# Second norm of a decoder layer: first token products placed ahead of the second half's sums, value weights split on ScalarE and VectorE

## The chip, the cores and the metric

One Trainium2 chip, 8 NeuronCores, one launch of one program on all of them. Each core has TensorE (PE), VectorE (DVE), ScalarE (ACT), GpSimd (POOL) and SyncE (SP, which here only issues transfers). The metric is the device time in microseconds of the slowest core. There is no transfer between cores: every core computes the first feed-forward block for all 512 tokens, and the rest of the layer for its own 64 tokens.

## What is computed

One decoder layer on `x` (512 tokens, 1024 features), float32:

```
h = x + 1/2 * gate1 * SwiGLU_1(adaLN(RMSNorm(x)))
n = modulate(rmsnorm(h, g_mix), sh2, sc2)          # the second norm
proj = n @ w_in                                    # q, k, v of two mixers, an indexer
y_A = stick_breaking_attention(...)                # 8 heads
y_B = dsa_attention(...)                           # top-128 keys by an indexer, ALiBi
h = h + gate2 * ((sig(n Wg_A) * y_A + sig(n Wg_B) * y_B) @ W_out)
h = h + 1/2 * gate3 * SwiGLU_2(adaLN(RMSNorm(h)))
```

`rmsnorm` divides each token by the root of the mean of its squares; `modulate` multiplies by `1 + scale` and adds `shift`. The change lies around the second norm and the first two products with `n`.

## The kernel before, in words

Features lie on the partitions in `KD` = 8 tiles of 128, tokens along the free dimension. To reach the wanted precision each product is made of three TensorE passes on operands split in a high part (rounded to fp32r) and a low part (the remainder): high by high, high by low, low by high. A weight tile is split by ScalarE, which writes the high part, and by another engine, which subtracts it and writes the low part.

**Stages.** (1) The vectors for the modulation, the first norm and the up products of the first feed-forward block. (2) Its down products, in units of two of the 22 hidden tiles; `W2_ORDER` = [4, 5, 6, 0, 1, 2, 3, 7] is the order of the eight output tiles, and output tile m gathers in PSUM bank m. The last two units are done by halves of the tokens (`th` = 0, then 1), so that the second norm of half 0 runs beside the last down products of half 1. (3) The second norm, its products with the key, value and indexer columns (`x_products`, weights `V_X`) and with the first half of the values' columns (`values(0, ...)`, weights `V_V0`), then the core's own queries. (4) Attention, gates, projections. (5) The second feed-forward block for 64 tokens, whose weights stream in through ring slots.

**The order of the work.** Each engine has one program written out by hand, and engines meet only at semaphores. Of the second norm:

- VectorE: `residual(o, th)` (L816) adds down tile o of half th to `h` and raises `h1`. `rstd_of(th)` (L821) inverts the root, `norm_x(m, th)` (L827) makes the scaled tile `nx`, `norm_lo(m, th)` (L833) makes the low part and raises `n1_lo`. Six of half 1's residuals stand inside the loop over m of half 0.
- ScalarE: `square1(th, o)` (L545) squares `h`, `std_of(th)` (L549) takes the root of the sum, `norm_hi(m, th)` (L554) makes the high part. Then it splits weights: `hi(hu)` (L533) writes the high part of half unit hu; `his(v)` does both halves of unit v. `his(V_V0)` stands between `std_of(1)` and half 1's `norm_hi`.
- GpSimd: `add_squares(th)` (L429) adds five squared tiles to the first, `ssq`. Then `lo(2)` and `lo(3)` (L421) make the low parts of `V_V0`; then come masks (L439 to L457), of which only `memset` at the end waits for TensorE, and then the low parts of the other split weights.
- TensorE: `norm_sum(th)` (L1153, L1155, L1157) sums `ssq` and the two last squares over the partitions into bank 4. Half 0's stands after the second down tile of half 1. After the last down tile come `norm_sum(1)`, `x_products(0)` (bank 1), `values(0, 0)` (bank 5), `x_products(1)` (bank 2), `values(0, 1)` (bank 6). In a trace the products of `x_products` and `values` are L1187, L1188 and L1189; `x_products` reads `x_hi` and is 200 columns wide, `values` reads `w_hi` and is 256 wide. `x_products(th)` waits at feature tile k for `n1_lo` of tile k; `values(0, 0)` waits for the low parts of `V_V0` by `lo_ready`.
- SyncE: `load(v)` (L339) fills ring slots in order. From unit `V_V1` on it waits on `w_used`, which TensorE raises when it has done with a half unit.

Of the kernel before, what the change touches and what calls it, by code (L numbers as in the profile page):

```python
# [16 lines left out]
F32 = mybir.dt.float32  # L17
# [3 lines left out]
ALU = mybir.AluOpType  # L21
# [6 lines left out]
KD = D // P  # L28
# [27 lines left out]
V_X, V_V0, V_QI, V_QS, V_QD, V_K, V_V1 = 0, 1, 2, 4, 6, 8, 10  # L56
# [10 lines left out]
for v in range(V_END):  # L67
    k = ORDER.pop(0)
# [5 lines left out]
SPLITS = [0, 1, 2, 3] + list(range(2 * V_K, 2 * V_V1 + 2))  # L74
# [17 lines left out]
def half_tokens(th):  # L92
    return slice(th * HALF, (th + 1) * HALF)


def layer_kernel(nc, columns, xT, ada_head, ada_rest, first_up, up1, down1, xw, gate_bias, stream, out):
    ctx = ExitStack()
    with ctx:
# [13 lines left out]
        def sem(name):  # L112
            return ctx.enter_context(nc.semaphore(name))
# [130 lines left out]
        h1, sq1, ssq1, sum1, std1, rstd1 = (sem(v) for v in ("h1", "sq1", "ssq1", "sum1", "std1", "rstd1"))  # L244
# [1 line left out]
        own_n_done, own_h_done = sem("own_n_done"), sem("own_h_done")  # L246

        ring_in = [sem(f"ring_in{i}") for i in range(SLOTS)]
        hu_hi, hu_lo, w_used = sem("hu_hi"), sem("hu_lo"), sem("w_used")
        staged, q_turned, bias_in = sem("staged"), sem("q_turned"), sem("bias_in")  # L250

        x_tile, wi_done = sem("x_tile"), sem("wi_done")
# [24 lines left out]


        def lo_ready(hu):
            return hu_lo, SPLITS.index(hu) + 1  # L280

        def arrived(hu):
            k = SLOT_OF[hu // 2]
# [18 lines left out]
        def half_columns(hu):  # L302
            n = XW * KD // 2 if hu < 2 else HALF_SLOT
            return slice(hu % 2 * n, hu % 2 * n + n)

        def raw_half(hu):
            return ring[SLOT_OF[hu // 2]][:, half_columns(hu)]

        def hi_half(hu):
            if hu < 2:  # L310
                return x_hi[hu][:]
            return split_hi[hu // 2][:, hu % 2 * HALF_SLOT:(hu % 2 + 1) * HALF_SLOT]

        def lo_half(hu):

            return ring_lo[SLOT_OF[hu // 2]][:, half_columns(hu)]
# [59 lines left out]
        def _(pool):  # L376
# [42 lines left out]
            def lo(hu):  # L419
                pool.wait_ge(hu_hi, SPLITS.index(hu) + 1)  # L420
                g.tensor_tensor(lo_half(hu), raw_half(hu), hi_half(hu).bitcast(F32), ALU.subtract).then_inc(hu_lo, 1)  # L421

            def add_squares(th):
                tok = half_tokens(th)
                for o in range(1, ADDED + 1):
                    pool.wait_ge(sq1, th * KD + o + 1)
                    if o >= 2:
                        pool.wait_ge(ssq1, ADDED * th + o - 1)
                    g.tensor_tensor(ssq[:, tok], ssq[:, tok], nt[:, o % 2, tok], ALU.add).then_inc(ssq1, 1)  # L429
# [2 lines left out]
            lo(1)  # L432
            add_squares(0)
            add_squares(1)
            lo(2)
            lo(3)

            pool.wait_ge(down_tiles, 2 * KD)
            g.iota(penalty[:], pattern=[[-1, S]], base=OWN0, channel_multiplier=1,  # L439
# [23 lines left out]
        def _(act):  # L463
# [61 lines left out]
            def hi(hu):  # L525
                act.wait_ge(*arrived(hu))
                if hu < 2:
                    act.wait_ge(ada_sum, ADA_TILES)
                elif hu // 2 == V_V1:
                    act.wait_ge(w_used, 2 * V_V0 + 2)  # L530
                else:
                    act.wait_ge(*used(UNITS1 - 1))
                a.activation(hi_half(hu), raw_half(hu), ACT.Copy).then_inc(hu_hi, 1)  # L533

            def his(v):
                hi(2 * v)
                hi(2 * v + 1)

            def square1(th, o):
                tok = half_tokens(th)  # L540
                act.wait_ge(h1, th * KD + o + 1)
                if o >= 3:
                    act.wait_ge(ssq1, ADDED * th + o - 2)
                dst = ssq[:, tok] if o == 0 else nt[:, o % 2, tok]
                a.activation(dst, h[:, W2_ORDER[o], tok], ACT.Square).then_inc(sq1, 1)  # L545

            def std_of(th):
                act.wait_ge(sum1, th + 1)
                a.activation(ssq[:, half_tokens(th)], ps[:, 4, half_tokens(th)], ACT.Sqrt, bias=eps[:]).then_inc(std1, 1)  # L549

            def norm_hi(m, th):
                act.wait_ge(nx1, KD * th + m + 1)
                tok = half_tokens(th)
                a.activation(n_hi[:, m, tok], nx[:, m, tok], ACT.Identity, bias=mod[:, 24 + m:25 + m]).then_inc(n1_hi, 1)  # L554
# [8 lines left out]
            std_of(0)  # L563
            for m in range(KD):
                norm_hi(m, 0)
                if m in (1, 2, 3, 4, 6, 7):
                    square1(1, {1: 2, 2: 3, 3: 4, 4: 5, 6: 6, 7: 7}[m])
            std_of(1)
            his(V_V0)
            for m in range(KD):  # L570
                norm_hi(m, 1)
            his(V_K)
# [112 lines left out]
            for c in range(2):  # L685
                m = slice(4 * c, 4 * c + 4)
# [18 lines left out]
        def _(dve):  # L705
            v = nc.vector
# [106 lines left out]
            def residual(o, th):  # L813
                m, tok = W2_ORDER[o], half_tokens(th)
                dve.wait_ge(down_tiles, KD * th + o + 1)
                v.scalar_tensor_tensor(out=h[:, m, tok], in0=ps[:, m, tok], scalar=half_gate[:, 0, m:m + 1],  # L816
                                       in1=h[:, m, tok], op0=ALU.mult, op1=ALU.add).then_inc(h1, 1)

            def rstd_of(th):
                dve.wait_ge(std1, th + 1)  # L820
                v.reciprocal(ssq[:, half_tokens(th)], ssq[:, half_tokens(th)]).then_inc(rstd1, 1)  # L821

            def norm_x(m, th):
                tok = half_tokens(th)
                if m == 0:
                    dve.wait_ge(rstd1, th + 1)
                v.scalar_tensor_tensor(out=nx[:, m, tok], in0=h[:, m, tok], scalar=nscale[:, 1, m:m + 1], in1=ssq[:, tok],  # L827
                                       op0=ALU.mult, op1=ALU.mult).then_inc(nx1, 1)

            def norm_lo(m, th):  # L830
                tok = half_tokens(th)
                dve.wait_ge(n1_hi, KD * th + m + 1)
                v.scalar_tensor_tensor(out=n_lo[:, m, tok], in0=nx[:, m, tok], scalar=mod[:, 24 + m:25 + m],  # L833
                                       in1=n_hi[:, m, tok].bitcast(F32), op0=ALU.add, op1=ALU.subtract).then_inc(n1_lo, 1)
# [9 lines left out]
            for m in range(KD):  # L844
                if m in (0, 1, 2, 3, 5, 6):
                    residual({0: 2, 1: 3, 2: 4, 3: 5, 5: 6, 6: 7}[m], 1)
                norm_lo(m, 0)
                if m + 2 < KD:
                    norm_x(m + 2, 0)
            rstd_of(1)  # L850
            norm_x(0, 1)
            norm_x(1, 1)
# [151 lines left out]
            for c in range(2):  # L1004
                m = slice(4 * c, 4 * c + 4)
# [12 lines left out]
            for c in range(2):  # L1018
                m = slice(4 * c, 4 * c + 4)
# [24 lines left out]
        def _(pe):  # L1044
# [100 lines left out]
            def norm_sum(th):  # L1145

                tok = half_tokens(th)
                pe.wait_ge(ssq1, ADDED * (th + 1))
                if th == 0:
                    pe.wait_ge(h1, KD + 1)  # L1150
                else:
                    pe.wait_ge(std1, 1)
                pe.matmul(ps[:, 4, tok], share[:], ssq[:, tok], start=th == 0, stop=False, skip_group_check=True)  # L1153
                pe.wait_ge(sq1, KD * (th + 1) - 1)
                pe.matmul(ps[:, 4, tok], share[:], nt[:, KD % 2, tok], start=False, stop=False, skip_group_check=True)  # L1155
                pe.wait_ge(sq1, KD * (th + 1))
                pe.matmul(ps[:, 4, tok], share[:], nt[:, (KD - 1) % 2, tok], start=False, stop=True,  # L1157
                          skip_group_check=True).then_inc(sum1, 1)
# [8 lines left out]
            for th in range(2):  # L1167
                for o, m in enumerate(W2_ORDER):
# [6 lines left out]
                    ins.then_inc(down_tiles, 1)  # L1175
                    if th == 1 and o == 1:
                        norm_sum(0)
            norm_sum(1)


            def split(hu, sub):
# [2 lines left out]
            def token_product(dst, k, j, w, first, last):  # L1184

                tok = slice(j * P, (j + 1) * P)
                pe.matmul(dst, n_hi[:, k, tok], w[0], start=first, stop=False, skip_group_check=True)  # L1187
                pe.matmul(dst, n_hi[:, k, tok], w[1], start=False, stop=False, skip_group_check=True)  # L1188
                return pe.matmul(dst, n_lo[:, k, tok], w[0], start=False, stop=last, skip_group_check=True)  # L1189

            def x_columns(k, c0, c1):
                return split(k // 4, slice(k % 4 * XW + c0, k % 4 * XW + c1))

            def x_products(th):
                for k in range(KD):
                    pe.wait_ge(n1_lo, KD * th + k + 1)
                    for j in (2 * th, 2 * th + 1):
                        ins = token_product(ps[:, 1 + th, (j % 2) * XW:(j % 2 + 1) * XW], k, j, x_columns(k, 0, XW),
                                            k == 0 and j % 2 == 0, k == KD - 1)
                    if th and k % 4 == 3:  # L1200
                        ins.then_inc(w_used, 1)
                if th == 0:
                    ins.then_inc(x_tile, 1)
# [224 lines left out]
            for k in range(KF):  # L1428
                if k == 2:
                    turn_middle(UP_PAIRS - 1)  # L1430
                hu = 2 * V_D + k
# [96 lines left out]
```

## Time and profile before

| what | us |
|---|---|
| time before, median of 3 runs (628.85 to 678.81) | 629.11 |
| the profiled execution's own time | 629.97 |
| its span, from the first to the last instruction of the slowest core (core 5) | 628.4 |
| spans of the eight cores | 618.7 to 628.4 |

PE is busy 91% of the span, DVE 49%, ACT 27%, POOL 12%. The time is 1.6 us more than the span; that difference lies around the first and last instruction. In all rows below the times are microseconds from the start of the span of the core named, core 5 if none is named. A matmul of two float32 operands runs as several instructions, so that "x2" can stand on one row for one call.

### The profile page before, as it was taken

The numbers are of one execution on the slowest core, as the hardware profiler recorded it, in microseconds if no ns is written. First come the engines' busy times: TensorE is split into PE (matmuls) and PEld (weight loads), VectorE is DVE, ScalarE is ACT, GpSimd is POOL, SyncE is SP. The second block draws the span as 40 slices with busy tenths as digits, with TensorE's granted clock in tenths as the row PEclk, the third lists the DMA queues.
The fourth block names the chain that finished last, engine by engine and source line by source line (L and its number), as shares of the span: only waits on it lengthen the run. The fifth ranks groups of instructions, "written<-read, shape, count | busy, mean of one in ns | idle before, by whom it ended". The sixth has DMA issues, their size and how long they took to land.

```text
span 628.4 us, 8473 instructions; the slowest of 8 cores (618.7 to 628.4 us)
## 1 busy us (share of the span) xinstructions
PE 575.0 (91%) x3123; PEld 456.0 (73%) x3123; DVE 306.8 (49%) x480; ACT 172.3 (27%) x233; POOL 78.3 (12%) x105
## 2 busy tenths in 40 slices
PE   2699999999899699997799999989999999689985
PEld 2688888878687588885688888979778976466621
DVE  3499764656656458556321221587268851311101
ACT  4433533113123032233021212454442432210000
POOL 2000010111111111111000000639620000000000
PEclk9999999999899899999799999989999999989999
DMA  8994566757657576756466563110773599999995
GB/s 231 334 336 173 135 199 184 204 181 241 234 169 252 193 253 210 275 185 234 187 195 207 170 213 96 57 69 5 250 283 123 192 305 339 342 339 343 335 327 220
DMA packets 24376, 138.52 MB, mean 220 GB/s; under 512 B 2832, under 2 KB 3088, under 8 KB 12048
## 3 DMA queue, kind: packets, MB, share of 16 engines
q1 hardware_dynamic: 16272, 108.62, 51.9%
q0 software_dynamic: 8064, 29.36, 14.2%
q8 instruction: 25, 0.41, 0.3%
q14 instruction: 15, 0.12, 0.1%
HBM read 137.71 MB, written 0.26 MB: 220 GB/s over the span
## 4 chain that ended last, share of the span: by engine, by line
PE 48%; DMA 29%; DVE 9%; issue 8%; SPq 3%; ACT 2%; DVEq 0%; POOLq 0%; ACTq 0%
DMA ada_ring<-ada_rest 22%; PE ps L1232 9%; PE ps L1046 7%; PE ps L1048 7%; PE ps L1047 7%; DMA ring<-stream 5%; DVE ada_ring L710 5%; SPq L339 3%; PE ps L1102 2%; PE ps L1103 2%; PE ps L1107 2%; PE ps L1187 2%; PE ps L1188 2%; PE ps L1189 2%; DMA h<-xT 2%
## 5 line engine op out<-in xcount | busy, mean ns | idle before, releaser
L1046 PE MATMUL ps<-n_hi,w_hi 128*128 128x512 f32 x312 | 123.4, 395 | 9.1 <-DVE w_lo L750 9.1
L1047 PE MATMUL ps<-n_lo,w_hi 128*128 128x512 f32 x312 | 122.8, 394 | 0.0
L1048 PE MATMUL ps<-n_hi,w_lo 128*128 128x512 f32 x296 | 116.2, 392 | 0.0
L750 DVE TENSOR_TENSOR w_lo<-raw,w_hi 128x2048 fp32r<-128x2048 f32 x29 | 66.4, 2290 | 88.6 <-ACT w_hi L503 88.6
L710 DVE SCALAR_TENSOR_TENSOR ada_ring<-ada_ring,sc 128x1024 f32<-128x1024 f32 x56 | 67.7, 1223 | 72.1 <-DMA ada_ring<-ada_rest 71.6
L1046 PE MATMUL ps<-mid,w_hi 128*128 128x512 f32 (+1 forms) x208 | 75.2, 362 | 7.1 <-DVE w_lo L750 7.1
L503 ACT ACTIVATE w_hi<-raw 128x2048 fp32r<-128x2048 f32 x29 | 55.4, 1912 | 84.5 <-PE ps L1048 84.2
L1046 PEld LDWEIGHTS ps<-n_hi,w_hi 128*128 128x128 f32 x312 | 59.2, 190 | 23.8 <-issue 11.4
L1047 PE MATMUL ps<-mid,w_hi 128*128 128x512 f32 (+1 forms) x208 | 74.8, 359 | 0.0
L1048 PE MATMUL ps<-mid,w_lo 128*128 128x512 f32 (+1 forms) x208 | 74.6, 359 | 0.0
L1047 PEld LDWEIGHTS ps<-n_lo,w_hi 128*128 128x128 f32 x312 | 59.4, 191 | 12.1
L1048 PEld LDWEIGHTS ps<-n_hi,w_lo 128*128 128x128 f32 x296 | 56.4, 191 | 11.9
L417 POOL DMA_DIRECT2D ada_ring<-ada_rest x56 | 29.8, 532 | 259.5 <-DVE ada_ring L710 197.7
L1046 PEld LDWEIGHTS ps<-mid,w_hi 128*128 128x128 f32 x208 | 39.7, 191 | 13.6 <-issue 7.9
L517 ACT ACTIVATE mid<-nt 128x512 fp32r<-128x512 f32 x22 | 13.6, 633 | 128.8 <-DVE nt L789 128.8
L1232 PE MATMUL ps<-ring,own_n 128*64 128x256 f32 x352 | 41.7, 391 | 2.8 <-DVE own_n L1024 2.8
L1048 PEld LDWEIGHTS ps<-mid,w_lo 128*128 128x128 f32 x208 | 39.7, 191 | 5.8
L1047 PEld LDWEIGHTS ps<-mid,w_hi 128*128 128x128 f32 x208 | 39.7, 191 | 5.8
L1232 PEld LDWEIGHTS ps<-ring,own_n 128*64 128x64 f32 x352 | 25.4, 140 | 14.9 <-issue 3.9
L1188 PE MATMUL ps<-ring_lo,n_hi 128*128 128x256 f32 (+1 forms) x96 | 28.0, 292 | 0.0
L1232 PE MATMUL ps<-ring,mid_own 128*64 128x512 f32 x88 | 20.9, 601 | 6.3 <-DMA ring<-stream 6.3
L1232 PE MATMUL ps<-ring,n_own 128*64 128x256 f32 x224 | 26.1, 382 | 0.0
(246 smaller groups left out, 733.3 us busy)
## 6 DMA issues: line engine op xcount, KB each, us to landing
ring<-stream SPq DMA_DIRECT2D x59, 1024.0 KB, 17.5
ada_ring<-ada_rest POOLq DMA_DIRECT2D x56, 512.0 KB, 5.3
raw<-up SPq DMA_DIRECT2D x18, 1024.0 KB, 6.5
raw<-down SPq DMA_DIRECT2D x11, 1024.0 KB, 5.3
slab<-ada_head SPq DMA_DIRECT2D x8, 1024.0 KB, 22.4
first_raw<-first_up SPq DMA_DIRECT2D x8, 512.0 KB, 19.8
h<-xT SPq DMA_DIRECT2D x4, 512.0 KB, 11.1
ring<-xw SPq DMA_DIRECT2D x1, 800.0 KB, 8.2
```

The source lines that it names most:

```text
L339: sp_q.dma_start(ring[slot][:], stream[v - 1]).then_inc(ring_in[slot], 16)
L417: pool.dma_start(ada_ring[:, t % 2, :], ada_rest[t]).then_inc(ada_in[t % 2], 16)
L503: a.activation(w_hi[u % 2][:], raw[u % 2][:], ACT.Copy).then_inc(hi_done, 1)
L517: a.activation(mid[:, 2 * i + t, 0, :], nt[:, t, :], ACT.Copy).then_inc(mid_hi_done, 1)
L710: v.scalar_tensor_tensor(out=w, in0=w, scalar=1.0, in1=sc[:], op0=ALU.mult, op1=ALU.mult, accum_out=sum_at).then_inc(done, 1)
L750: v.tensor_tensor(w_lo[u % 2][:], raw[u % 2][:], w_hi[u % 2][:].bitcast(F32), ALU.subtract).then_inc(lo_done, 1)
L1046: pe.matmul(dst, whi, xhi, start=first, stop=False, skip_group_check=True)
L1047: pe.matmul(dst, whi, xlo, start=False, stop=False, skip_group_check=True)
L1048: return pe.matmul(dst, wlo, xhi, start=False, stop=last, skip_group_check=True)
L1102: pe.matmul(dst, whi, n_hi[:, k, :], start=k == 0, stop=False, skip_group_check=True)
L1188: pe.matmul(dst, n_hi[:, k, tok], w[1], start=False, stop=False, skip_group_check=True)
L1232: ins = pe.matmul(dst[c * OWN:(c + 1) * OWN], x, w[c], start=first, stop=last, skip_group_check=True)
```

## The change

On TensorE `norm_sum(1)` leaves its place after the last down tile. `x_products(0)` now follows the last down product, behind a new wait for the fifth residual of half 1 (down tile 1, whose bank 1 it writes), and `norm_sum(1)` stands in its midst, ahead of feature tile 6. On ScalarE the two high parts of `V_V0` move ahead: the first behind `norm_hi(5, 0)`, the second behind the last square, ahead of `std_of(1)`. The two low parts of `V_V0` move from GpSimd to VectorE, between the last `norm_lo` of half 0 and `rstd_of(1)`, with a semaphore of their own, `v0_lo`. GpSimd goes from the added squares straight to the masks. No product, no transfer and no byte is added or removed.

```diff
@@ semaphores
-        hu_hi, hu_lo, w_used = sem("hu_hi"), sem("hu_lo"), sem("w_used")
+        hu_hi, hu_lo, v0_lo, w_used = sem("hu_hi"), sem("hu_lo"), sem("v0_lo"), sem("w_used")
         def lo_ready(hu):
-            return hu_lo, SPLITS.index(hu) + 1
+            if hu in (2, 3):
+                return v0_lo, hu - 1
+            return hu_lo, SPLITS.index(hu) + (1 if hu < 2 else -1)
@@ GpSimd
             add_squares(0)
             add_squares(1)
-            lo(2)
-            lo(3)
@@ ScalarE
             std_of(0)
             for m in range(KD):
                 norm_hi(m, 0)
+                if m == 5:
+                    hi(2)
                 if m in (1, 2, 3, 4, 6, 7):
                     square1(1, {1: 2, 2: 3, 3: 4, 4: 5, 6: 6, 7: 7}[m])
+            hi(3)
             std_of(1)
-            his(V_V0)
             for m in range(KD):
                 norm_hi(m, 1)
@@ VectorE
                 norm_lo(m, 0)
                 if m + 2 < KD:
                     norm_x(m + 2, 0)
+            for hu in (2, 3):
+                dve.wait_ge(hu_hi, SPLITS.index(hu) + 1)
+                v.tensor_tensor(lo_half(hu), raw_half(hu), hi_half(hu).bitcast(F32), ALU.subtract).then_inc(v0_lo, 1)
             rstd_of(1)
@@ TensorE
                     if th == 1 and o == 1:
                         norm_sum(0)
-            norm_sum(1)
             def x_products(th):
                 for k in range(KD):
+                    if th == 0 and k == 0:
+                        pe.wait_ge(h1, KD + 5)
+                    elif th == 0 and k == 6:
+                        norm_sum(1)
                     pe.wait_ge(n1_lo, KD * th + k + 1)
```

## Rows read from the trace of the kernel before

**Rows 1.** Span and mean granted TensorE clock of each core.

```profile
core 0: 618.7 us, clock 0.964
...
core 5: 628.4 us, clock 0.978
```

**Rows 2.** Busy us of PE, PEld, DVE, ACT, POOL, then granted clock, DMA share, GB/s.

```profile
444.40:503.00 58.60, 58.60 (x371) 47.87 (x371) 39.21 (x72) 22.53 (x36) 9.87 (x5) 1.00 0.62 211
503.00:590.00 87.00, 79.51 (x673) 53.09 (x673) 24.05 (x56) 19.01 (x39) 0.00 (x0) 0.96 0.99 334
```

**Rows 3.** Instructions of PE in order of time: start, duration.

```profile
405.04 0.59 PE L1153 MATMUL ps<-ssq,share 128*128 128x256 f32 x2
...
406.14 0.47 PE L1046 MATMUL ps<-mid,w_hi 128*128 128x256 f32 x1
...
414.85 0.28 PE L1048 MATMUL ps<-mid,w_lo 128*128 128x256 f32 x1
...
418.58 1.19 PE L1157 MATMUL ps<-nt,share 128*128 128x256 f32 x2 [0.51 <-ACT nt L545]
419.21 0.73 PE L1187 MATMUL ps<-x_hi,n_hi 128*128 128x200 f32 x1
...
427.40 0.30 PE L1187 MATMUL ps<-w_hi,n_hi 128*128 128x256 f32 x1
...
433.17 0.26 PE L1187 MATMUL ps<-x_hi,n_hi 128*128 128x200 f32 x1
...
444.37 1.95 PE L1232 MATMUL ps<-ring,n_own 128*64 128x256 f32 x16
```

**Rows 4.** The same columns, by microsecond, around the first x products.

```profile
418.00:419.00 1.00, 0.49 (x2) 0.45 (x2) 0.67 (x2) 0.44 (x2) 0.00 (x0) 0.50 0.98 418
...
425.00:426.00 1.00, 1.00 (x11) 1.00 (x11) 1.00 (x1) 0.00 (x0) 1.00 (x1) 1.00 0.00 0
```

**Rows 5.** One line on core 0: ns min/median/max, first and last start.

```profile
L1187 PE MATMUL ps<-x_hi,n_hi x32: 257/275/424, 413.3 to 429.7; 128*128 128x200 f32 x32
...
L1187 PE MATMUL ps<-w_hi,n_hi x64: 280/283/364, 418.8 to 489.3; 128*128 128x256 f32 x64
```

**Rows 6.** Instructions of DVE in order of time: start, duration, idle before.

```profile
407.17 1.75 DVE L821 RECIPROCAL ssq<-ssq 128x256 f32<-128x256 f32 x1 [1.38 <-ACT ssq L549]
...
412.36 0.47 DVE L816 SCALAR_TENSOR_TENSOR h<-ps,half_gate,h 128x256 f32<-128x256 f32 x1
...
417.79 0.87 DVE L833 SCALAR_TENSOR_TENSOR n_lo<-nx,mod,n_hi 128x256 fp32r<-128x256 f32 x2
420.44 1.75 DVE L821 RECIPROCAL ssq<-ssq 128x256 f32<-128x256 f32 x1 [1.78 <-ACT ssq L549]
422.65 4.35 DVE L827 SCALAR_TENSOR_TENSOR nx<-h,nscale,ssq 128x256 f32<-128x256 f32 x3 [0.46 <-DVE ssq L821]
426.93 0.47 DVE L833 SCALAR_TENSOR_TENSOR n_lo<-nx,mod,n_hi 128x256 fp32r<-128x256 f32 x1
...
431.60 1.62 DVE L833 SCALAR_TENSOR_TENSOR n_lo<-nx,mod,n_hi 128x256 fp32r<-128x256 f32 x3
```

**Rows 7.** Instructions of ACT in order of time.

```profile
418.02 0.42 ACT L545 ACTIVATE nt<-h 128x256 f32<-128x256 f32 x1
...
420.24 1.99 ACT L533 ACTIVATE w_hi<-ring 128x1024 fp32r<-128x1024 f32 x2
```

**Rows 8.** A subtraction of the same shape on DVE in the first stage.

```profile
L745 DVE TENSOR_TENSOR w_lo<-first_raw,w_hi x8: 1218/1219/1226, 25.4 to 65.5; 128x1024 fp32r<-128x1024 f32 x8
```

**Rows 9.** Instructions of POOL in order of time.

```profile
414.89 0.73 POOL L429 TENSOR_TENSOR ssq<-ssq,nt 128x256 f32<-128x256 f32 x1 [0.54 <-ACT nt L545]
421.43 4.90 POOL L421 TENSOR_TENSOR ring_lo<-ring,w_hi 128x1024 fp32r<-128x1024 f32 x2 [5.81 <-ACT w_hi L533]
...
427.59 1.97 POOL L445 TENSOR_SCALAR penalty<-penalty,second 128x512 f32<-128x512 f32 x1 [0.24 <-POOL not_valid L441]
...
433.57 1.59 POOL L450 TENSOR_TENSOR not_valid<-not_valid,future 128x512 f32<-128x512 f32 x1
```

## The prediction

> **What bounds the kernel now.** I read the spans of the cores first [rows 1]: core 5 is the slowest with 628.4 us, core 0 takes 618.7. The profiled execution took 629.97 us, 1.57 more than the longest span and 0.86 more than the median of 629.11; I work in core 5's times and carry the difference over to the median. Next I looked at which resource fills each stretch [rows 2]. From 444.4 to 503 PE is busy in all of the 58.6 us while the DMA engines work at a share of 0.62; from 503 to 590 it is the other way round, DMA at 0.99 and 334 GB/s. So up to 503 PE sets the pace and frees the ring slots, and from there the stream of weights does. Last I read the norm in order of time on PE [rows 3]. The last down product starts at 414.85, and down products follow each other every 0.12 us, so PE could go on at 414.97. The first x product starts at 419.21. In these 4.24 us PE does only the three sums of half 1, in pieces, waiting for their inputs. The granted clock falls meanwhile: it is 0.50 (1.2 GHz) from 418 and 1.00 (2.4 GHz) again in the microsecond from 425 [rows 4]. So the 48 instructions of `x_products(0)` last from 419.21 to 427.40, 8.19 us.
>
> **TensorE, the part on the path.** What would `x_products(0)` take at full clock? The same 48 instructions for half 1 and the 48 of `values(0, 1)` run from 433.17 to 444.37, 11.20 us; `values(0, 0)`, 427.40 to 433.17, takes 5.77, so half 1's x products take 5.43, 0.68 per feature tile. Core 0 confirms it: there the x products start at 413.3 and the values at 418.8, 5.5 us, so that core never lost its clock here [rows 5]. The sums between busy products cost what half 0's do: down products stop for them at 405.04 and go on at 406.14, with a first one 0.19 us longer than the usual 0.28, so 1.29 us [rows 3]. New schedule: x tiles 0 to 5 from 414.97 to 419.04, sums to 420.33, tiles 6 and 7 to 421.69, `values(0, 0)` to 427.46, x of half 1 to 432.89, `values(0, 1)` to 438.66, where 444.37 stood. That is 5.71 us earlier: 2.95 from the gap (4.24 less 1.29) and 2.76 from the clock (8.19 less 5.43).
>
> **Is everything there in time?** The new wait for the fifth residual of half 1 is met: it starts at 412.36 and takes 0.47 [rows 6]. Behind it all of PE queues, but it has passed 2 us before PE comes. The low parts of half 0 end with tiles 6 and 7, issued together from 417.79 to 418.66 [rows 6]; PE wants tile 6 at 420.33 and tile 5, the one before 417.79, at 418.4. The last square of half 1 runs from 418.02 to 418.44 [rows 7], and the sums want it after 419.04. The margin of 0.6 us has to cover what `hi(2)` adds on ScalarE: two high parts take 1.99 us, so one takes 1.0 [rows 7]. It lands in the waits that ScalarE has for `nx` in that loop; I count up to 0.2 us of delay and nothing on PE. `hi(3)` runs from about 418.5 to 419.5, before the root of half 1 could start. No transfer is issued otherwise by any of this; SP's `load` waits for PE and moves with it.
>
> **VectorE, the part that comes next.** The two subtractions of `V_V0` go here. The same shape takes 1.22 us each on DVE in the first stage [rows 8], so they run from 418.66 to 421.10. PE needs the first at 421.69 and the second four tiles into the values, so they hide; the bounds are 2.4 us alone and, with the loss to GpSimd's masks worked out below (1.1 us), 3.5 us. Queued behind them is the reciprocal of half 1. In half 0 it starts 2.13 us after the first sum (405.04 to 407.17); in half 1 that gives 421.17, just behind the subtractions. Before, it started at 420.44 [rows 6], so the second norm's half 1 begins 0.7 us later. But then the shape of the stretch changes. Before, the three `norm_x` from 422.65 took 4.35 us; such operations alone follow each other every 0.40 us (two `norm_lo` in 0.87), so 1.2 would do. The 3.15 us lie beside the two subtractions of GpSimd, 421.43 to 426.33 [rows 9], and these are what the change takes away. So: reciprocal 421.2, `norm_x` from 423.4 (2.21 later, as before), the first `norm_lo` of half 1 at 424.6 in place of 426.93, and with the old 6.29 us from there (426.93 to 431.60 plus 1.62) the last one done at 430.9. PE wants the last tile at 427.46 + 7 x 0.68 = 432.2. There are 1.3 us to spare.
>
> What eats into that is the masks. GpSimd is done with the squares at 415.62 (414.89 plus 0.73) and starts them then, not at 426.33, 10.7 us earlier. The first that reads memory then runs from about 416.9, and the two-input one of 433.57 falls at 422.9 to 424.5, onto half 1's `norm_x`. A mask with one input beside the norm cost little: the thirteen operations from 426.93 take 6.29 us where thirteen times 0.40 make 5.2, so 1.1 us lost over more than two masks of 1.97. A two-input mask may hold DVE for all its length, 1.59, and there are two. Bounds for PE's wait: nothing, and 2 x 1.59 less the 1.3 to spare, 1.9 us. As the old 6.29 us hold some loss already, I take 0.3, near the lower end.
>
> Here the Trainium skill speaks against the change: SBUF — State Buffer, section "Who interferes with whom", says that a VectorE instruction with two inputs in SBUF and a GpSimd instruction that reads SBUF exclude each other for a whole instruction. By that rule the `norm_x` stall above is explained, but one-input masks should block as much, which the 1.1 us don't show; this is the last rival.
>
> **Sum.** 5.71 - 0.3 = 5.4 us earlier on PE at the start of the queries' products. From there PE is dense to 503, and the ring slots that start the saturated stream come free 5.4 us earlier. Span 628.4 - 5.4 = 623.0; execution 629.97 - 5.4 = 624.6; against the median 629.11 - 5.4 = 623.7.
>
> **Rivals.**
> 1. *Only the gap is gained where it counts.* Core 0 shows no half clock, so it gains 2.95 + 0.07 = 3.0 us. If the slowest core of an execution is of that kind, or another short wait lets the clock fall in the same place, the time is 629.1 - 3.0 = 626.1. For it: cores differ. Against it: here the slowest core is one that lost the 2.76 us, and core 0 ends 9.7 us before it. 20%.
> 2. *The stream doesn't move.* If the transfers from 503 on are bound by the chip's memory whatever PE does, the gain vanishes into waits for ring slots: 629.1. For it: 0.99 and 334 GB/s. Against it: the share of 0.62 before, and the cores themselves. Core 0 starts its values at 418.8 and ends 199.9 us later; core 5 at 427.4 and ends 201.0 later [rows 1, 3, 5]. A start 8.6 us apart comes out 9.7 us apart at the end. 8%.
> 3. *GpSimd's masks and DVE exclude each other fully: slower.* Seven masks that read memory, of 1.3 to 1.6 us when undisturbed (my estimate from 1.59), then lie from 416.9 on between the end of half 0's norm, the two subtractions and half 1's norm, and each lets one DVE operation through. Two of them push the subtractions' end from 421.1 to about 424, the reciprocal to 426, and three or four more push the last `norm_lo` from 430.9 to about 439. PE then ends the values at 439 + 0.68 + 5.77 = 445.5, 1.1 us later than before, and in waits that long the clock falls again for part of 2.8 us, say 1.2: 631.4. It turns from gain to loss when the last `norm_lo` ends after 444.37 - 5.77 - 0.68 = 437.9. Against it: the 1.1 us above. 5%.
>
> The other 67% is for the forecast, with a range of its own of 622.5 to 625.0 (no stall at all and a core that ends its stream a little closer to PE; or a stall of 1.6).
>
> **How the numbers follow.** The range takes in the forecast and rival 1 and stops short of rivals 2 and 3, which hold 13%: 622.0 to 627.4. A measurement of this kernel tells about 2% from no change, 12.6 us; to be faster by that it would have to reach 616.5, more than twice the whole sum: 2%. Slower by that is beyond even rival 3: 1%. Within 2%: 97%.
>
> **What would show it.** Right: PE goes from the last down product to x products 0.12 us later and with no wait up to the first query product 29.4 - 5.4 = 24.0 us on, with a granted clock of 1.00 through it; the DVE subtractions take 2.4 to 3.5 us in all; the three `norm_x` of half 1 take 1.2 us plus at most one mask; the stretch from the first values product to the end of the span stays at 200 to 201 us, plus the 0.0 to 0.3 by which PE waits. Wrong: a wait of PE on `n_lo` in `x_products(1)` over 1 us (then the masks' price is off, towards rival 3), a clock of 0.50 within the x products (rival 1), or waits of PE for ring slots grown by as much as the norm gained (rival 2).

## The result, and the profile after

The changed kernel takes 624.33 us (median of 5 runs, 623.1 to 625.5) beside 628.85 of the kernel before (median of 5). The ratio is 0.994, 95% interval 0.9918 to 0.9962: 2.4 to 5.2 us faster, about 3.8, and "same" at 2%. The forecast was 623.7, within 622.0 to 627.4. A second set of 12 runs against 29 of the kernel before gave 0.9944 (0.9923 to 0.9966). The ratios leave out executions in which the cores of one die show a lower granted clock and take several per cent longer, such as the 678.81 us of the kernel before.

The profiled execution took 623.1 us. Its slowest core is core 0; the spans of two cores:

```profile
core 0: 621.6 us, clock 0.964
...
core 2: 612.0 us, clock 0.968
```

TensorE of core 0 in order of time, first column the start, second the duration; it answers to [rows 3]:

```profile
412.98 0.28 PE L1053 MATMUL ps<-mid,w_lo 128*128 128x256 f32 x1
413.10 0.26 PE L1191 MATMUL ps<-x_hi,n_hi 128*128 128x200 f32 x1
...
417.10 0.61 PE L1158 MATMUL ps<-ssq,share 128*128 128x256 f32 x2
...
418.23 0.44 PE L1191 MATMUL ps<-x_hi,n_hi 128*128 128x200 f32 x1
...
419.74 0.30 PE L1191 MATMUL ps<-w_hi,n_hi 128*128 128x256 f32 x1
...
425.50 0.26 PE L1191 MATMUL ps<-x_hi,n_hi 128*128 128x200 f32 x1
...
427.44 0.33 PE L1191 MATMUL ps<-x_hi,n_hi 128*128 128x200 f32 x1 [0.26 <-DVE n_lo L835]
...
431.88 0.30 PE L1191 MATMUL ps<-w_hi,n_hi 128*128 128x256 f32 x1
...
437.74 1.51 PE L1240 MATMUL ps<-ring,n_own 128*64 128x256 f32 x12
```

The first x product now stands 0.12 us behind the last down product, where 4.36 us lay between the two starts before. The sums begin at 417.10 without a wait, the x products go on at 418.23, and the values start at 419.74, 6.6 us after the first x product. The only wait long enough for this view to note is the one at 427.44; shorter ones lie at the tiles on either side of it. The granted clock over the whole of it, in the column behind the five engines:

```profile
413.00:437.70 24.70, 24.44 (x201) 23.78 (x199) 21.14 (x42) 13.76 (x26) 19.15 (x14) 1.00 0.25 86
```

It is 1.00 (2.4 GHz) throughout, where [rows 4] has 0.50. But half 1's x products, 425.50 to 431.88, take 6.38 us and not 5.43. What they waited for is on VectorE, here with the same columns; it answers to [rows 6]:

```profile
416.73 2.85 DVE L854 TENSOR_TENSOR ring_lo<-ring,w_hi 128x1024 fp32r<-128x1024 f32 x2
419.50 1.74 DVE L823 RECIPROCAL ssq<-ssq 128x256 f32<-128x256 f32 x1
421.35 2.58 DVE L829 SCALAR_TENSOR_TENSOR nx<-h,nscale,ssq 128x256 f32<-128x256 f32 x3
423.85 0.48 DVE L835 SCALAR_TENSOR_TENSOR n_lo<-nx,mod,n_hi 128x256 fp32r<-128x256 f32 x1
...
424.64 1.51 DVE L835 SCALAR_TENSOR_TENSOR n_lo<-nx,mod,n_hi 128x256 fp32r<-128x256 f32 x1
426.07 0.83 DVE L829 SCALAR_TENSOR_TENSOR nx<-h,nscale,ssq 128x256 f32<-128x256 f32 x1
...
429.20 1.27 DVE L835 SCALAR_TENSOR_TENSOR n_lo<-nx,mod,n_hi 128x256 fp32r<-128x256 f32 x3
```

and on GpSimd, which answers to [rows 9]:

```profile
416.98 2.42 POOL L446 TENSOR_SCALAR not_valid<-not_valid,cols 128x512 f32<-128x512 f32 x1
419.56 1.49 POOL L448 TENSOR_SCALAR future<-penalty 128x512 f32<-128x512 f32 x1 [0.16 <-POOL not_valid L446]
421.19 1.28 POOL L450 TENSOR_TENSOR not_valid<-not_valid,future 128x512 f32<-128x512 f32 x1
...
424.29 1.58 POOL L454 TENSOR_TENSOR penalty<-penalty,future 128x512 f32<-128x512 f32 x1
425.84 1.66 POOL L455 TENSOR_SCALAR not_valid<-not_valid 128x512 f32<-128x512 f32 x1
```

The reader is to lay the last two fences side by side. The two subtractions take 2.85 us in place of 2.44 beside the one-input mask of 416.98. The three `norm_x` of 421.35 take 2.58 in place of 1.2 beside the two-input mask of 421.19 to 422.47. The `norm_lo` of 424.64 takes 1.51 in place of 0.47, and ends a little after the two-input mask of 424.29 to 425.87 does. That last one is for feature tile 1; the next for tile 2 is behind a `norm_x` of 0.83, beside the one-input mask of 425.84, and ends at 427.29, and PE's wait ends at 427.44.

### The profile page after: what moved, and what is told of

Its sections match the earlier page's. It is cut to its first block, busy times and chain, and to the rows that moved or that the text cites. A ratio compares the mean times of both kernels' runs of the same rounds, so it can differ in the third digit from the quotient of the medians.

```text
span 621.6 us, 8473 instructions; the slowest of 8 cores (612.0 to 621.6 us)
## 1 busy us (share of the span) xinstructions
PE 573.2 (92%) x3122; PEld 454.5 (73%) x3123; DVE 307.0 (49%) x482; ACT 172.0 (28%) x233; POOL 73.9 (12%) x103
## 4 chain that ended last, share of the span: by engine, by line
PE 50%; DMA 28%; DVE 9%; issue 8%; SPq 3%; ACT 2%; DVEq 0%; POOLq 0%; ACTq 0%
DMA ada_ring<-ada_rest 21%; PE ps L1240 9%; PE ps L1051 8%; PE ps L1052 8%; PE ps L1053 8%; DMA ring<-stream 5%; DVE ada_ring L712 4%; SPq L341 2%; PE ps L1107 2%; PE ps L1108 2%; PE ps L1112 2%; DMA h<-xT 2%; PE ps L1191 1%; PE ps L1193 1%; PE ps L1192 1%
## 5 line engine op out<-in xcount | busy, mean ns | idle before, releaser
L1051 PE MATMUL ps<-n_hi,w_hi 128*128 128x512 f32 x312 | 123.2, 395 | 6.9 <-DVE w_lo L752 6.9
L1107 PE MATMUL ps<-n_hi,w_hi 128*128 128x512 f32 x56 | 23.6, 422 | 2.9 <-ACT n_hi L491 2.9
```

Source lines behind the costliest of these rows:

```text
L1051: pe.matmul(dst, whi, xhi, start=first, stop=False, skip_group_check=True)
L1107: pe.matmul(dst, whi, n_hi[:, k, :], start=k == 0, stop=False, skip_group_check=True)
```

## The experiments

Where the profile of a core ends depends on more than this stretch: over the cores and traces of this study the last down product starts anywhere from 406 to 419 us after a core's first instruction, and what lies ahead of it is the same in all kernels. So each trace is read between landmarks of PE on each core: the last down product, the first and the last product on `n_own`, the end of the span (starts, to 0.1 us). The table gives means over the eight cores, in brackets the lowest and highest core, from one trace of each kernel; the ratio is to the kernel before on the same chip, from 11 or 12 runs of each kernel (5 for the first row of the changed kernel, 7 for the last two), with its 95% interval.

| kernel | last down to first query product | first to last on n_own | from there to the end | ratio |
|---|---|---|---|---|
| before | 28.1 (26.7 to 29.7) | 83.1 | 100.5 | |
| changed | 24.8 (24.7 to 24.8) | 82.9 | 99.6 | 0.994 (0.9918 to 0.9962) |
| changed, again | 24.8 (24.7 to 24.8) | 82.9 | 100.9 | 0.9944 (0.9923 to 0.9966) |
| products first only | 28.9 (27.8 to 30.4) | 83.1 | 100.9 | 1.0004 (0.9984 to 1.0024) |
| splits only | 28.9 (28.2 to 29.7) | 82.9 | 100.8 | 1.0001 (0.9979 to 1.0024) |
| clock held | 26.7 (26.7 to 26.8) | 83.1 | 100.3 | 0.9982 (0.9959 to 1.0006) |
| masks late | 23.7 (23.7 to 23.7) | 83.8 | 100.3 | 0.9931 (0.9907 to 0.9955) |
| forty more | 29.6 (29.6 to 29.6) | 82.9 | 101.0 | 1.0021 (1.0001 to 1.0040) |
| masks in two | 23.7 (23.7 to 23.7) | 82.9 | 100.6 | 0.9941 (0.9922 to 0.9961) |
| sums last | 24.9 (24.9 to 24.9) | 82.9 | 100.9 | 0.9933 (0.9907 to 0.9959) |
| early on GpSimd | 24.9 (24.9 to 25.0) | 83.1 | 100.6 | 0.9938 (0.9915 to 0.9961) |

The times of a set are compared only with the kernel before of that set, whose median was 631.6 us in two sets of the experiments and 632.0 in that of the last row.

The stretch from the first to the last product on `n_own` shows a small effect that was not forecast: it is 82.9 us in the five kernels that make the low parts of `V_V0` on VectorE and start the masks early, and 83.1 in the four that make the low parts on GpSimd. The 0.2 us arise some 54 us after the first query product; what brings them about was not followed.

**Products first only.** Is the order on TensorE the whole change?

```diff
 (against the changed kernel)
+            add_squares(1)
+            lo(2)
+            lo(3)
...
-                if m == 5:
-                    hi(2)
...
-            hi(3)
             std_of(1)
+            his(V_V0)
...
-            for hu in (2, 3):
-                dve.wait_ge(hu_hi, SPLITS.index(hu) + 1)
-                v.tensor_tensor(lo_half(hu), ...).then_inc(v0_lo, 1)
```

> The changed order on TensorE alone; the splits of V_V0 stay as before (ScalarE behind the root of half 1, subtractions on GpSimd ahead of the masks). Theory (PE paces this stretch; the move of the splits is what lets the values follow at once): x products at full clock right behind the last down product, sums in their midst, but values(0, 0) then waits for GpSimd: root at about 5.6 us after the last down product (418.68 less 413.10 in the changed kernel), two high parts 2.0, first subtraction 2.45, so the values start near 10 us after it in place of 6.6, and half 1's norm on DVE is held by the subtractions as before (4.35 us for three norm_x). From the first x product to the first query product 26.5 to 28 us on every core (changed kernel 24.6; before, from the last down product, 29.4 on a core whose clock fell and 26.8 on one whose clock held). Time 1 to 3 us above the changed kernel, 625.5 to 628. Rival A (the order on TensorE is the whole change, the splits don't matter): 24.6 to 25 us and 624 to 624.5.

Measured: 28.9 us, and a ratio of 1.0004. The x products did come first, but the gain was spent, all of it, which is more than the theory gave. PE's wait on core 0, with its total, count and longest in us:

```profile
PE ps L1186 <- POOL ring_lo L421: 3.0, 2, 2.8
```

and the granted clock, behind the five engines, in that wait and after it:

```profile
419.00:420.00 1.00, 0.00 (x0) 0.00 (x0) 1.00 (x1) 1.00 (x2) 0.71 (x1) 1.00 0.00 0
...
423.00:424.00 1.00, 1.00 (x6) 0.81 (x4) 1.00 (x1) 0.00 (x0) 1.00 (x1) 0.50 0.00 0
```

The gap has moved from ahead of the x products to ahead of the values, 3.0 us on GpSimd's subtractions, and the clock falls behind it as it fell before. The theory's direction held (the values wait for the splits) and rival A fell; the price of the clock was left out of the theory's 26.5 to 28 us. Core 1, the only one whose clock stayed at 1.00, took 27.8 us, and the seven others 28.4 to 30.4. Even without a clock loss this order by itself is 1.1 us worse than the kernel before with its clock held (26.7, below).

**Splits only.** The other half alone.

```diff
 (against the changed kernel)
                     if th == 1 and o == 1:
                         norm_sum(0)
+            norm_sum(1)
...
-                    if th == 0 and k == 0:
-                        pe.wait_ge(h1, KD + 5)
-                    elif th == 0 and k == 6:
-                        norm_sum(1)
```

> The splits of V_V0 on ScalarE and VectorE as in the change, TensorE in the order of before. Theory: PE is in no wait for these splits in the kernel before (its values follow the x products with no gap), so nothing is gained on the path: the gap of 4.24 us and the fallen clock stay, 29.4 us on a core whose clock falls, 26.8 on one whose clock holds; time 628 to 629, within 0.2% of before. DVE starts half 1's norm with norm_x in 2.6 us or less in place of 4.35. Rival B (the relief of DVE by itself is the gain): 625 to 626.

Measured: 28.9 us and 1.0001; rival B fell. VectorE was relieved as forecast:

```profile
419.00 2.85 DVE L854 TENSOR_TENSOR ring_lo<-ring,w_hi 128x1024 fp32r<-128x1024 f32 x2
...
423.62 2.56 DVE L829 SCALAR_TENSOR_TENSOR nx<-h,nscale,ssq 128x256 f32<-128x256 f32 x3
```

2.56 us for the three `norm_x`, where [rows 6] has 4.35, and no gain from it: nothing on PE waited for them. Each half alone is worth nothing that could be measured, both together 3.4 us on the mean core against the kernel before and 4.1 against either half.

**Clock held.** Are the gap and the clock two separate terms? The kernel before, with 19 matmuls more that do no useful work, 6 ahead of the first sum, 8 ahead of the second, 5 ahead of the third. The wait for the added squares moves behind the first six.

```diff
 (against the kernel before, in norm_sum)
+            def fill(n):
+                for _ in range(n):
+                    pe.matmul(ps[:, 1, 0:HALF], w_hi[0][:, 0:P], mid[:, KF - 2, 0, half_tokens(0)], start=True, stop=True,
+                              skip_group_check=True)
...
+                    pe.wait_ge(h1, KD + 5)
+                    fill(6)
...
+                if th:
+                    fill(8)
...
+                if th:
+                    fill(5)
```

> The kernel before with 19 more matmuls, which fill PE's three waits for its inputs between the last down product and the last sum of half 1; their results go into bank 1 and are overwritten. Nothing is moved. Theory (gain = a gap of 2.95 us that every core has + a clock loss of 2.76 us that only some cores have): the x products still start 4.2 to 4.6 us after the last down product, but the granted clock stays 1.00 and they take 5.4 to 5.5 us on every core, none 8.2. From the last down product to the first query product 26.8 to 27.2 us on all eight cores. The slowest core gains up to 2.7 us: time 626 to 628. Rival C (clock falls for another reason than PE's waits): some cores still take 7 to 8.3 us for the x products, time as before, 628.5 or more with the fillers' delay.

Measured: 26.7 to 26.8 us on all eight cores, just under the 26.8 to 27.2 expected. Two lines on core 2, whose x products took 8.3 us in the profile of before (411.0 to 419.3):

```profile
L1187 PE MATMUL ps<-w_hi,n_hi x64: 280/283/364, 419.3 to 489.6; 128*128 128x256 f32 x64
...
L1187 PE MATMUL ps<-x_hi,n_hi x32: 258/275/728, 411.0 to 430.1; 128*128 128x200 f32 x32
```

and here with the clock held:

```profile
L1198 PE MATMUL ps<-w_hi,n_hi x64: 278/283/365, 420.6 to 491.0; 128*128 128x256 f32 x64
...
L1198 PE MATMUL ps<-x_hi,n_hi x32: 258/274/425, 415.1 to 431.5; 128*128 128x200 f32 x32
```

Start of the x products to start of the values: 5.5 us, as on every core (5.4 to 5.5), and the granted clock is 1.00 on all eight from the last down product to the first query product. So the clock falls because PE waits here, rival C fell, and with the clock held all cores of before are alike. Holding it takes the mean core from 28.1 us (28.9 in splits only, which has the same order on PE) to 26.7, and the rest of the change from 26.7 to 24.8. In time it gave 0.9982, about 1.1 us, with an interval that still includes none.

**Masks late.** Are the 0.95 us that half 1's x products took beyond 5.43 due to the masks?

```diff
 (against the changed kernel, GpSimd)
-            pool.wait_ge(down_tiles, 2 * KD)
+            pool.wait_ge(own_n_done, 1)
             g.iota(penalty[:], ...
```

> The changed kernel, with GpSimd's masks held until DVE is done with the norm (own_n_done), so that none of them lies beside it. Theory (the 0.95 us that half 1's x products take more than 5.43 in the changed kernel, 425.50 to 431.88 on its core 0, are DVE operations held by masks, above all the norm_lo of 1.51 us beside the two-input mask of 424.29): the three norm_x take 1.2 to 1.3 us in place of 2.58, no norm_lo is over 0.6, half 1's x products take 5.4 to 5.5 us, first x product to first query product 23.6 to 23.8 in place of 24.6; time 0.8 to 1.0 us below the changed kernel, 623.2 to 623.7, if nothing later waits for a mask. Rival D (DVE's pace, not the masks, is what x_products(1) waits for): 24.4 to 24.6 us, no change of time. Rival E (the later masks push GpSimd's other splits onto the indexer's score): DVE's score operations grow by more than 1 us and the time is that of the changed kernel or worse.

Measured: 23.7 us to the first query product, so rival D fell. VectorE and PE of core 0:

```profile
421.39 1.28 DVE L829 SCALAR_TENSOR_TENSOR nx<-h,nscale,ssq 128x256 f32<-128x256 f32 x3
422.58 0.48 DVE L835 SCALAR_TENSOR_TENSOR n_lo<-nx,mod,n_hi 128x256 fp32r<-128x256 f32 x1
...
450.28 0.70 DVE L900 TENSOR_SCALAR score<-relu,wi 128x512 f32<-128x512 f32 x1 [3.62 <-ACT relu L612]
451.09 6.35 DVE L903 SCALAR_TENSOR_TENSOR score<-relu,wi,score 128x512 f32<-128x512 f32 x3
```

```profile
PE ps L1311 <- DVE score L903: 0.6, 1, 0.6
```

Three `norm_x` in 1.28 us, `norm_lo` back at 0.48. But the stretch after it grew from 82.9 to 83.8: the low parts of `V_K` and `V_V1` on GpSimd slid onto the indexer's score, whose last three operations took 6.35 us in place of 2.46, and PE waits 0.6 us for the score. Both the theory and rival E hold, each for one place; of 1.0 us gained, 0.9 is given back. The ratio, 0.9931, has no changed kernel beside it in the same set and can't tell 0.1 us from 1.0.

**Forty more.** Does the end follow PE one to one, through the saturated stream? 40 matmuls of 256 columns more ahead of the first query product.

```diff
 (against the changed kernel)
             pe.wait_ge(own_n_done, 1)
+            for _ in range(40):
+                pe.matmul(ps[:, 3, 0:256], n_hi[:, 0, 0:P], w_hi[1][:, 0:256], start=True, stop=True, skip_group_check=True)
             group(V_QI, 4, 0, 0, n_own)
```

> The changed kernel with 40 more matmuls of 256 columns ahead of the first query product, 0.12 us each, 4.8 us of busy PE; their results are overwritten. Theory (the end of the kernel follows PE one to one from this place, through the saturated stream as well): the span from the last down product on grows by 4.8 us, the end of the stream (last product on n_own to the end of the span) stays at 99.5 to 100.3 us on average over the cores; time 4.4 to 5.0 us above the changed kernel, that is at the kernel before. Rival F (the stream is bound by memory whatever PE does, and takes up what PE loses or gains): the last stretch shrinks by 2 us or more and the time is under 2.5 us above the changed kernel.

> The changed kernel once more, as the neighbour of the three below. Every theory: 24.6 to 24.8 us from the last down product to the first query product on all cores, 4.0 us less than the mean over the cores of before where about half of them lose their clock (28.1 to 28.9 in the runs so far); time 3.8 to 4.7 us below the kernel before, ratio 0.9930 to 0.9945.

Measured beside each other: the first stretch is 4.8 us longer, the last one the same (101.0 and 100.9), the ratio 1.0021 in place of 0.9944, which is 4.8 us of 630. The changed kernel again met its expectation on PE and in the ratio. The last stretch lies above the 99.5 to 100.3 us expected, but so does that of its neighbour: the expectation had gone by one profile. PE's added work and what follows it on core 5, the slowest:

```profile
441.03 4.96 PE L1269 MATMUL ps<-w_hi,n_hi 128*128 128x256 f32 x40
445.92 3.46 PE L1240 MATMUL ps<-ring,n_own 128*64 128x256 f32 x30
```

Rival F, which is the prediction's rival 2, fell: a later PE is not made up for in the stream. In time the 4.8 us are known to about 1.8 to either side.

**Masks in two.** The two masks that only write and the first three with one input stay early; the rest waits.

```diff
 (against the changed kernel, GpSimd)
             g.tensor_scalar(future[:], penalty[:], 0.0, None, ALU.is_lt).then_inc(masks, 1)
             pool.wait_ge(masks, 5)
+            pool.wait_ge(own_n_done, 1)
             g.tensor_tensor(not_valid[:], not_valid[:], future[:], ALU.add).then_inc(masks, 1)
```

> The changed kernel with GpSimd's masks cut in two: the two that only write and the first three with one input stay where they are, the rest, with both two-input ones, waits until DVE is done with the norm. Theory (with the masks held as a whole PE's 0.95 us came back, but GpSimd's weight splits slid onto the indexer's score, 6.35 us for three score operations, and PE waited there): from the last down product to the first query product 23.7 to 24.0 us, the three score operations 2.5 us with the first at 2.05 or less, and 83.0 us from the first to the last product on n_own (83.8 with all masks held); time 0.7 to 1.0 us below the changed kernel. Rival G (one-input masks hold DVE as much as two-input ones): 24.3 us or more to the first query product, no gain in time.

Measured: 23.7 us and 82.9, so both stretches are as good as the better one of the two kernels above. The three `norm_x` of core 0 and the score's operations:

```profile
413.21 2.85 DVE L855 TENSOR_TENSOR ring_lo<-ring,w_hi 128x1024 fp32r<-128x1024 f32 x2
...
417.83 1.27 DVE L830 SCALAR_TENSOR_TENSOR nx<-h,nscale,ssq 128x256 f32<-128x256 f32 x3
...
446.49 2.05 DVE L901 TENSOR_SCALAR score<-relu,wi 128x512 f32<-128x512 f32 x1 [3.62 <-ACT relu L613]
448.63 2.47 DVE L904 SCALAR_TENSOR_TENSOR score<-relu,wi,score 128x512 f32<-128x512 f32 x3
```

This is 1.0 us less on PE than the changed kernel on every core, with no wait of PE for `norm_lo` left. In time the same set gave medians of 627.12 and 628.23, but ratios of 0.9941 and 0.9944: a gain of the whole kernel isn't shown, as 1.0 us is 0.16% and the intervals are 0.2% to either side. Rival G, which would have kept 24.3 us, fell. It doesn't clear the one-input masks: they cost the subtractions 0.4 us (2.85), where PE wasn't waiting.

**Sums last.** Does the place of the sums, ahead of tile 6, matter?

```diff
 (against the changed kernel)
-                    elif th == 0 and k == 6:
-                        norm_sum(1)
...
             x_products(0)
+            norm_sum(1)
             values(0, 0)
```

> The changed kernel with the sums of half 1 behind all of x_products(0) instead of ahead of its tile 6. Theory (the place in the midst matters through DVE, which waits for the sums' root and is what x_products(1) waits for): the sums come 1.36 us later (two tiles of 0.68), the reciprocal 1.0 us later (it stood 0.35 behind the root because of the subtractions), all of the extra 1.0 shows in x_products(1): 25.4 to 25.9 us from the last down product to the first query product in place of 24.7; time 0.7 to 1.2 us above the changed kernel. Rival H (the place doesn't matter as long as the sums are behind the first products): 24.7 us.

Measured: 24.9 us, 0.15 more than the changed kernel and not 1.0; the ratio, 0.9933, shows no loss either. The theory missed; rival H is close. VectorE of core 0, whose last down product starts at 416.1 in this trace:

```profile
423.73 1.75 DVE L823 RECIPROCAL ssq<-ssq 128x256 f32<-128x256 f32 x1 [1.02 <-ACT ssq L549]
425.59 1.63 DVE L829 SCALAR_TENSOR_TENSOR nx<-h,nscale,ssq 128x256 f32<-128x256 f32 x3
427.14 0.47 DVE L835 SCALAR_TENSOR_TENSOR n_lo<-nx,mod,n_hi 128x256 fp32r<-128x256 f32 x1
```

Counted from the last down product, the reciprocal starts 7.6 us after it, where it is 6.5 in the changed kernel (419.50 less 412.98), so 1.1 later, about the 1.0 expected. But the masks don't move with it. The first two-input mask (424.32 to 425.62) is over when the `norm_x` come, these take 1.63 us in place of 2.58, and the first `norm_lo` is only 0.2 later (11.0 us for 10.9). A collision missed gives back what the delay cost. The expectation had moved one engine and left the other out.

**Early on GpSimd.** Which part of the moved split counts, the early high parts or the engine of the low parts?

```diff
 (against the changed kernel)
             add_squares(1)
+            lo(2)
+            lo(3)
...
-            for hu in (2, 3):
-                dve.wait_ge(hu_hi, SPLITS.index(hu) + 1)
-                v.tensor_tensor(lo_half(hu), ...).then_inc(v0_lo, 1)
```

> The changed kernel with the two subtractions of V_V0 back on GpSimd, ahead of the masks, while the high parts stay in their new, early places on ScalarE. Theory (the engine matters, not only the time: a GpSimd subtraction of 2.45 us holds DVE's two-input operations, here the last norm_x and norm_lo of half 0, which the x products wait for): the subtractions run from about 1.7 and 4.5 us after the last down product, norm_lo of tiles 6 and 7 come 1.5 to 2.5 us later than in the changed kernel, PE waits about 2 us ahead of tile 6 in x_products(0), and half 1 loses little because the masks then lie later; 25.3 to 26.3 us from the last down product to the first query product, more where the clock falls in the wait; time 0.6 to 1.5 us above the changed kernel. Rival I (only the early place of the high parts matters): 24.8 us or less, time as the changed kernel.

Measured: 24.9 us, 0.2 more than the changed kernel (24.93 and 24.77). The hold is there as forecast, GpSimd and VectorE of core 0:

```profile
413.41 2.61 POOL L421 TENSOR_TENSOR ring_lo<-ring,w_hi 128x1024 fp32r<-128x1024 f32 x1 [1.10 <-ACT w_hi L533]
418.34 2.40 POOL L421 TENSOR_TENSOR ring_lo<-ring,w_hi 128x1024 fp32r<-128x1024 f32 x1 [2.33 <-ACT w_hi L533]
```

```profile
413.69 2.60 DVE L829 SCALAR_TENSOR_TENSOR nx<-h,nscale,ssq 128x256 f32<-128x256 f32 x1
...
416.61 0.87 DVE L835 SCALAR_TENSOR_TENSOR n_lo<-nx,mod,n_hi 128x256 fp32r<-128x256 f32 x2
```

A `norm_x` of 2.60 us in place of 0.47. But the second subtraction starts only at 418.34, as its high part stands on ScalarE behind a `norm_hi` and a square that the hold delays, and half 0's last two `norm_lo` slip in between. PE waits 0.7 us for that square, where the theory had 2:

```profile
PE ps L1159 <- ACT nt L545: 0.7, 1, 0.7
```

The masks then come later and disturb half 1 less. The forecast of 25.3 to 26.3 was too high, and rival I's 24.8 too low by little: most of what the moved splits bring (28.9 us in products first only, 24.9 here) is the early place of the high parts. The engine is worth 0.2 us here and the 0.2 us in the stretch behind; in time neither shows (0.9938).

## Why the prediction was right, and where its sizes were off

- **The gap closes and the clock holds.** Both terms were right in mechanism. The x products follow at 0.12 us, the sums cost 1.30 us with no wait (417.10 to 418.23, and the x product there is 0.17 longer than usual), forecast 1.29, the clock is 1.00 throughout. Clock held shows the second term by itself.
- **What the slowest core gains.** Here a term was sized wrong. The forecast counted 2.76 us of clock in full because core 5 of one profile had lost it. The traces of before and of splits only show losses from 0 to 3 us, core by core, and the slowest core of a profile is one of those that reached the last down product late, whatever its clock. A core that loses the clock in full gains 29.7 less 24.8, 4.9 us; one that holds it gains 26.7 less 24.8, 1.9. The measured 3.8 (2.4 to 5.2) lies between, near the mean core's 3.4 and the 0.2 of the stretch behind: this fits a mixture over cores, of which the likeliest case and rival 1 are the ends. That the time is such a mixture is argued, not shown by itself. Rival 1's 3.0 was also too high for its own core: it took the gap of 2.95 from core 5, while on core 0 of before the x products start 4.07 us behind the last down product and not 4.36, which makes it 2.66. The forecast's 5.4 lies just outside the measured interval. I had this spread before me in [rows 1, 5] and priced it only as a rival.
- **PE's wait in half 1.** The term of 0.3 us measured about 1.0 (24.8 in place of 23.7), inside its bounds of 0 and 1.9 and right at the 1 us that the prediction named as a sign of being wrong. The masks did it, as named, and masks in two took it away. The step that failed is the check against the last tile: `norm_lo` of tile 7 had 1.3 us to spare on paper and ended at 430.47 in the changed kernel, 0.2 after PE would have wanted it (425.50 and 7 times 0.68). By then PE no longer waited for it: it had been held earlier, at tiles 1 and 2 (427.44), and then for three tiles by VectorE's pace of 0.79 per tile against PE's 0.68.
- **The subtractions on VectorE.** 2.85 us within 2.4 to 3.5, and hidden. The reciprocal starts 2.40 us after the first sum, forecast 2.13, as the subtractions ahead of it end only then.
- **The relief of VectorE.** The 3.15 us beside GpSimd's subtractions are gone, but 1.4 of them came back beside a mask: 2.58 for three `norm_x`, within "1.2 plus at most one mask".
- **Rival 2, the stream.** Fell by forty more: 4.8 us on PE are 4.8 us at the end. The prediction's sign for it, 200 to 201 us from the first values product to the end of the span, was too narrow: the cores spread from 199.7 to 202.5 before and from 198.7 to 202.3 in the changed kernel, with means of 200.7 and 200.5.
- **Rival 3, masks that exclude VectorE.** It fell as a whole, since the kernel got faster. Of the Trainium skill's rule, SBUF — State Buffer, section "Who interferes with whom", one part is borne out: two-input operations of VectorE and two-input operations of GpSimd do hold each other for a whole instruction (2.60 us beside a subtraction, 1.51 beside a mask). The rest is not: with one-input masks the hold measured 0.4 us on VectorE (0.83 for 0.47, 2.85 for 2.44), and the mask gave way too: the one at 416.98 took 2.42 us beside the two subtractions, where the same one took 1.57 in masks late.

What the experiments don't settle: whether masks in two is faster as a whole, by more than what its 1.0 us on PE says; and why the last stretch is 99.6 us in one profile of the changed kernel and 100.9 in the next.

## What to carry to other kernels

Two moves that each measure nothing can be one change: closing a gap on the busiest engine only pays if what it meets next is ready too, and otherwise the gap, with its clock loss, moves along. When an engine waits for a chain of tiles, check the first tiles against its pace and not only the last one, and place the work of a third engine that shares a path with the chain in the same drawing. Read a clock loss on all cores and over several traces before counting it in full.

## What the hardware showed that was not expected

The same wait of 4.0 to 4.4 us on PE costs cores of one launch different amounts of clock: in the profile of before the x products behind it take 5.5 us on three cores, 6.4 and 7.0 on two, 8.2 to 8.4 on three; 19 matmuls in that wait make it 5.4 to 5.5 on all eight.
